# A second x tile in two parts, one value slice split later, one gate division later, and a rotation table made on GpSimd

**Profiler page.** One profiled execution on the slowest core, in us unless ns is written; L12 is line 12 of the kernel. 1 busy time (PEld: TensorE's weight loads), 2 busy tenths in 40 slices (PEclk: granted clock), 3 DMA queues, 4 the chain that ended last, 5 costly groups with the idle time before them and its releaser, 6 DMA issues.

```text
span 193.3 us, 3124 instructions; the slowest of 8 cores (191.6 to 193.3 us)
## 1 busy us (share of the span) xinstructions
PE 186.4 (96%) x1063; PEld 159.9 (83%) x1063; DVE 150.2 (78%) x264; ACT 133.1 (69%) x252; POOL 70.9 (37%) x98
## 2 busy tenths in 40 slices
PE   6979999999999999998999999999999999999992
PEld 3658888888999999986788888899999988878892
DVE  5538797931998899899899985898998974496941
ACT  5257686711886888898999455599888985653920
POOL 4000000043535520100000099999999996320000
PEclk9999999999999999999999999999999999999998
DMA  6999999999999999837211530279797823689111
GB/s 174 212 319 311 334 332 321 259 216 243 312 307 303 312 297 312 233 79 152 61 54 54 165 59 0 72 189 130 172 258 184 141 69 109 184 167 301 56 54 54
DMA packets 22527, 36.54 MB, mean 189 GB/s; under 512 B 2208, under 2 KB 9120, under 8 KB 22512
## 3 DMA queue, kind: packets, MB, share of 16 engines
q1 hardware_dynamic: 21360, 32.16, 61.6%
q10 hardware_dynamic: 1152, 4.19, 6.9%
HBM read 35.78 MB, written 0.57 MB: 188 GB/s over the span
## 4 chain that ended last, share of the span: by engine, by line
PE 42%; POOL 23%; DVE 19%; ACT 5%; DMA 5%; issue 4%; SPq 1%; POOLq 0%; ACTq 0%
PE ps L1300 11%; PE ps L1298 11%; PE ps L1299 11%; POOL w_low L680 9%; DMA hT_loaded<-stream_d 5%; DVE w_low L990 4%; PE ps L1360 4%; DVE KTA L1099 3%; POOL w_high L679 3%; POOL OT L687 2%; POOL late_ht L680 2%; POOL w_low L679 1%; ACT w_high L752 1%; ACT x_rows L836 1%; POOL late_ht L679 1%
## 5 line engine op out<-in xcount | busy, mean ns | idle before, releaser
L1298 PE MATMUL ps<-w_high,hT 128*128 128x512 f32 (+1 forms) x161 | 56.8, 353 | 0.6 <-DVE x_rows L1122 0.6
L1300 PE MATMUL ps<-w_low,hT 128*128 128x512 f32 (+1 forms) x161 | 55.9, 347 | 0.0
L1299 PE MATMUL ps<-w_high,hT 128*128 128x512 f32 (+1 forms) x161 | 55.9, 347 | 0.0
L990 DVE TENSOR_TENSOR w_low<-w_loaded,w_high 128x512 fp32r<-128x512 f32 x57 | 37.0, 693 | 7.3 <-ACT w_high L752 7.2
L752 ACT ACTIVATE w_high<-w_loaded 128x512 fp32r<-128x512 f32 x57 | 33.4, 625 | 9.5 <-PE ps L1300 4.8
L1298 PEld LDWEIGHTS ps<-w_high,hT 128*128 128x128 f32 x161 | 30.5, 189 | 4.4 <-DVE w_low L990 0.9
L1300 PEld LDWEIGHTS ps<-w_low,hT 128*128 128x128 f32 x161 | 30.4, 189 | 3.9
L1299 PEld LDWEIGHTS ps<-w_high,hT 128*128 128x128 f32 x161 | 30.5, 189 | 3.6
L679 POOL CAST w_high<-w_loaded 128x512 fp32r<-128x512 f32 (+1 forms) x17 | 9.1, 538 | 52.4 <-DMA w_loaded<-stream_d 41.7
L680 POOL TENSOR_TENSOR w_low<-w_loaded,w_high 128x512 fp32r<-128x512 f32 (+1 forms) x17 | 21.8, 1283 | 1.4
L1221 DVE TENSOR_TENSOR PT<-ps,PT 128x512 fp32r<-128x512 f32 (+1 forms) x32 | 18.4, 617 | 4.1 <-ACT PT L930 4.1
(11 more groups left out here) (212 smaller groups left out, 385.1 us busy)
## 6 DMA issues: line engine op xcount, KB each, us to landing
w_loaded<-stream_d SPq DMA_DIRECT2D x48, 256.0 KB, 11.0
x_rows<-x_rows_d ACTq DMA_DIRECT2D x8, 512.0 KB, 8.4
hT_loaded<-stream_d SPq DMA_DIRECT2D x7, 512.0 KB, 12.5
w_loaded<-w_out_d SPq DMA_DIRECT2D x13, 256.0 KB, 3.4
w_loaded<-w_pgate_d SPq DMA_DIRECT2D x13, 256.0 KB, 3.8
U<-strip_scratch SPq DMA_DIRECT2D x8, 216.0 KB, 6.9
w_loaded<-stream_d SPq DMA_DIRECT2D x8, 128.0 KB, 12.2
U<-strip_scratch SPq DMA_DIRECT2D x8, 128.0 KB, 7.3
```

The lines of the kernel that those rows point to most:

```text
L990: dv.tensor_tensor(low(s), loaded(s), high(s).bitcast(F32), ALU.subtract).then_inc(w_lo_dve, 1)
L1298: pe.matmul(dst, lhs[0], rhs[0], start=first, stop=False, skip_group_check=skip)
L1299: pe.matmul(dst, lhs[1], rhs[0], start=False, stop=False, skip_group_check=skip)
L1300: return pe.matmul(dst, lhs[0], rhs[1], start=False, stop=last, skip_group_check=skip)
```

**Starting point.**

| | before |
|---|---|
| three runs, us | 194.24, 195.32, 195.17 (median 195.17) |
| profiled execution, us | 195.07 |
| its span, slowest core | 193.3 us (all cores 191.6 to 193.3) |
| TensorE busy | 186.4 us, 96% |
| VectorE busy | 150.2 us, 78% |
| ScalarE busy | 133.1 us, 69% |
| GpSimd busy | 70.9 us, 37% |
| DMA, share of 16 engines until 70 us | 0.84 to 1.01 |

**Task.**

```python
h = rms_norm(x, ln_g[i])                      # x (1, 1024, 1024)
proj = h @ w_in[i]
qa, ka, va, ga, qb, kb, vb, gb = jnp.split(proj, list(SPLITS), axis=-1)
...
ya = mixture_of_dilations(qa, ka, va, rel_bias).reshape(B, S, D_A)       # 8 heads of 64
...
kb = apply_rope(rms_norm(kb.reshape(B, S, N_KV_B, HEAD_DIM), kn_b[i]), cos, sin)
yb = gqa_dense_blocks(qb, kb, vb)                                        # 8 heads, 2 of keys
y = jnp.concatenate([ya * jax.nn.silu(ga), yb * jax.nn.silu(gb)], axis=-1)
x = x + y @ w_out[i]
x = x + (p[i] @ w_ple[i]) * jax.nn.sigmoid(x @ w_pgate[i])
```

**Modification.** The second tile of x (k = 1) is also loaded, converted and used in two halves, with its weight slice between them. The high and low part of `S_VA` are made behind the PSUM copies of step 7 in place of at the end of step 6. The third of the four gate divisions on GpSimd is made in unit 13 in place of 11. The table `tab_k`, used by the dense keys' rotation, is made by GpSimd after its slices of the projection in place of by VectorE in `tables`.

```diff
@@ -175,6 +175,19 @@
 STATS = {0: (0, 1), 3: (1, 4), 5: (4, MT + 1)}
 
 
+HALVED = 2
+
+
+def halves(k):
+
+    return ((0, 512), (512, SEQ)) if k < HALVED else ((0, SEQ),)
+
+
+def x_parts_before(k):
+
+    return min(k, HALVED) + k
+
+
 def stream_pieces():
 
 
@@ -182,8 +195,10 @@
     for s in range(1, S_OUT):
         _, k, c0, n, _ = SLICES[s]
         if s < S_GATES and c0 == KA:
-            pieces.append(("x", k, 0, SEQ))
+            pieces.append(("x", k, 0, halves(k)[0][1]))
         pieces.append(("w", s, c0, n))
+        if s < S_GATES and c0 == KA and k < HALVED:
+            pieces.append(("x", k, 512, 512))
     return pieces
 
 
@@ -327,8 +342,8 @@
         ident_in = sem("ident_in")
         warm_set = sem("warm_set")
         bias_in = sem("bias_in")
-        tables_in = sem("tables_in")
-        x_in = [sem(f"x_in{k}") for k in range(KT)]
+        tables_in, tab_k_set = sem("tables_in"), sem("tab_k_set")
+        x_in = [[sem(f"x_in{k}_{h}") for h in range(len(halves(k)))] for k in range(KT)]
         xn_in = [sem(f"xn_in{i}") for i in range(ROW_BUFFERS)]
         xn_sq = sem("xn_sq")
         x_first = [sem(f"x_first{i}") for i in range(2)]
@@ -600,9 +615,12 @@
                         if c == 0:
                             load_slice(0)
                     continue
-                if c0 == KA:
-                    sp.dma_start(x_raw(k, 0, SEQ), piece("x", k, 0)).then_inc(x_in[k], 16)
-                load_slice(s)
+                for h, (t0, t1) in enumerate(halves(k) if c0 == KA else ()):
+                    sp.dma_start(x_raw(k, t0, t1), piece("x", k, t0)).then_inc(x_in[k][h], 16)
+                    if h == 0:
+                        load_slice(s)
+                if c0 != KA:
+                    load_slice(s)
             for s in range(S_GATES, STEPS[1].stop):
                 load_slice(s)
             for dst, src, arrived in constants:
@@ -715,6 +733,12 @@
                 if by_pool(s):
                     split_slice(s)
 
+            gp.wait_ge(tables_in, 32)
+            for t, (tab, odd) in enumerate(((0, 0), (1, 1), (1, 0), (0, 1))):
+                ins = gp.tensor_tensor(tab_k[:, t], cs[:, tab],
+                                       gains[:, 3, odd::2].unsqueeze(1).broadcast_to([P, MT, HD // 2]), ALU.mult)
+            ins.then_inc(tab_k_set, 1)
+            gp.wait_ge(tab_k_set, 1)
             gp.wait_ge(xn_sq, MT)
             gp.wait_ge(w_lo_pool, KT)
             gp.memset(VAT[HD:, LAST_M].bitcast(F32), 0.0).then_inc(va_zero, 1)
@@ -731,8 +755,8 @@
                     gate_heads(u // 4 - 1)
                 if u == NB - 1:
                     zero_pad(2)
-                if u % 4 == 3 and u < UNITS - 1:
-                    divide_gate(u // 4)
+                if u in (3, 7, UNITS - 3):
+                    divide_gate(min(u // 4, 2))
                 if u == 0:
                     zero_pad(0)
                 if u == 8:
@@ -778,14 +802,17 @@
                         if c == 0:
                             hi_slice(0)
                     continue
-                if col == KA:
+                for h, (t0, t1) in enumerate(halves(k) if col == KA else ()):
                     act.wait_ge(gain_set, 1)
-                    act.wait_ge(x_in[k], 16)
-                    act.activation(x_part(0, k, 0, SEQ), x_raw(k, 0, SEQ), ACT.Copy, scale=gT[:, k:k + 1])\
+                    act.wait_ge(x_in[k][h], 16)
+                    act.activation(x_part(0, k, t0, t1), x_raw(k, t0, t1), ACT.Copy, scale=gT[:, k:k + 1])\
                         .then_inc(x_hi, 1)
+                    if h == 0:
+                        hi_slice(s)
                 if s == S_GATES - 2:
                     load_rows(0)
-                hi_slice(s)
+                if col != KA:
+                    hi_slice(s)
             for step in range(2):
                 for s in by_act(STEPS[step]):
                     hi_slice(s)
@@ -862,6 +889,7 @@
                     act.activation(rstd, msx, ACT.Sqrt).then_inc(x_root, 1)
                 if step == KT - 1:
                     keys_out()
+                    hi_slice(S_VA)
                     item_high(item_at(step))
                     act.wait_ge(rstd_ready, 1)
                     gates_out()
@@ -877,8 +905,6 @@
                     item_rooted(item_sum_at(step))
                 if item_at(step) is not None and step != KT - 1:
                     item_high(item_at(step))
-                if step == KT - 2:
-                    hi_slice(S_VA)
                 for m in SQUARES.get(step, ()):
                     square_rows(m)
                 for m in SQUARES.get(step, ()):
@@ -1002,10 +1028,7 @@
                                         in1=gains[:, 1], op0=ALU.mult, op1=ALU.mult)
                 link(dv.tensor_scalar(gains[:, 2], gains[:, 2], -float(HD) ** 0.5, None, ALU.mult))
                 for t, (tab, odd) in enumerate(((0, 0), (1, 1), (1, 0), (0, 1))):
-                    dv.tensor_tensor(tab_q[:, t], cs[:, tab, 0], gains[:, 2, odd::2], ALU.mult)
-                    ins = dv.tensor_tensor(tab_k[:, t], cs[:, tab],
-                                           gains[:, 3, odd::2].unsqueeze(1).broadcast_to([P, MT, HD // 2]),
-                                           ALU.mult)
+                    ins = dv.tensor_tensor(tab_q[:, t], cs[:, tab, 0], gains[:, 2, odd::2], ALU.mult)
                 link(ins)
 
             def bias_table():
@@ -1023,9 +1046,8 @@
             dv.wait_ge(gain_set, 1)
             for s in range(S_GATES):
                 _, k, col, _, _ = SLICES[s]
-                for c in range(col == KA and (2 if k == 0 else 1)):
-                    c0, c1 = (512 * c, 512 * c + 512) if k == 0 else (0, SEQ)
-                    dv.wait_ge(x_hi, k + 1 + (c if k == 0 else 1))
+                for c, (c0, c1) in enumerate(halves(k) if col == KA else ()):
+                    dv.wait_ge(x_hi, x_parts_before(k) + c + 1)
 
                     def x_low(dst, c0, c1):
                         return dv.scalar_tensor_tensor(out=dst, in0=x_raw(k, c0, c1), scalar=gT[:, k:k + 1],
@@ -1035,9 +1057,9 @@
                     if c1 == SEQ:
                         link(x_low(hT[:, k, SEQ:SEQ + HD], SEQ - HD, SEQ))
                     x_low(x_part(1, k, c0, c1), c0, c1).then_inc(x_lo, 1)
-                    if k == 0 and c == 0:
-                        lo_slice(0)
-                if s:
+                    if c == 0:
+                        lo_slice(s)
+                if col != KA:
                     lo_slice(s)
             for step in range(2):
                 for s in by_act(STEPS[step]):
@@ -1135,6 +1157,7 @@
 
             def dense_keys():
                 kb = rawKB[:, :, :, :].rearrange("p m h d -> p (m h) d")
+                dv.wait_ge(tab_k_set, 1)
                 dv.wait_ge(kb_root, 1)
                 link(dv.reciprocal(ssk, ssk))
                 link(dv.tensor_tensor(kb, kb, ssk.rearrange("p m h -> p (m h)").unsqueeze(2)
@@ -1151,6 +1174,7 @@
                     item_normed(7)
                 if step == KT - 1:
                     values_out()
+                    lo_slice(S_VA)
                 if item_sum_at(step) is not None and step < KT:
                     item_sums(item_sum_at(step))
                 if step == 6:
@@ -1178,8 +1202,6 @@
                     item_normed(item_sum_at(step))
                 if item_at(step) is not None and step != KT - 1:
                     item_low(item_at(step))
-                if step == KT - 2:
-                    lo_slice(S_VA)
                 if step in STATS and step:
                     row_stats(*STATS[step])
                 if step == KT:
@@ -1350,10 +1372,10 @@
                 for part_x, part_w in ((0, 0), (1, 0), (0, 1)):
                     for m in range(TILES_A):
                         if part_x + part_w == 0 and m % 4 == 0:
-                            pe.wait_ge(x_hi, k + 2 if k else m // 4 + 1)
+                            pe.wait_ge(x_hi, x_parts_before(k) + min(m // 4 + 1, len(halves(k))))
                             pe.wait_ge(w_hi, split_count(s))
                         if part_x and m % 4 == 0:
-                            pe.wait_ge(x_lo, k + 2 if k else m // 4 + 1)
+                            pe.wait_ge(x_lo, x_parts_before(k) + min(m // 4 + 1, len(halves(k))))
                         if part_w and m == 0:
                             wait_split(pe, s)
                         if m < LAST_M:
@@ -1369,7 +1391,7 @@
                     slice_by_parts(s)
                     continue
                 if c0 == KA:
-                    pe.wait_ge(x_lo, k + 2)
+                    pe.wait_ge(x_lo, x_parts_before(k) + 1)
                 wait_split(pe, s)
                 project(s, range(TILES_A) if c0 == KA else (0,), {KA: 0, QA: 6, QB: 7}[c0])
 
```

**Effect.** The edit cost 1.6% of the run time.

| | before | after |
|---|---|---|
| time of the compared runs, us | 194.24 to 195.32 | 197.38, 198.20 |
| ratio, 95% interval | | 1.0159 (1.013 to 1.0188) |
| span of the slowest core, us | 193.3 | 195.6 |
| spans of all cores, us | 191.6 to 193.3 | 193.5 to 195.6 |
| mean granted clock by core | 0.997 to 1.000 | 0.991 on five cores, 0.999 to 1.000 on three |

The change made the kernel slower by 1.6%, about 3.1 us. In the two profiled executions the slowest cores differ by 2.3 us (195.6 against 193.3 us), less than 3.1 us; the slowest core before lay 0.9 us above the median of its execution.

A forecast was written before the change was run, and what follows sets the result against it. TensorE was taken to bound the kernel, busy for 186.4 of 193.3 us. Terms: -1.2 + 0.95 + 0.2 - 0.2 = -0.25 us, or about 194.8 us, between 193.9 and 195.7.

The forecast's parts named there:

- TensorE's first gap closes, 1.2 us: At the second tile of x, halves remove nearly all of TensorE's 1.1 us wait and idle time around it: 1.2 us gained.
- The table on GpSimd falls into idle time; 0.2 us for interference: The table's four products fill GpSimd's idle time next to busy VectorE; 0.2 us lost as they get in each other's way.
- What VectorE is freed of ends in its wait for the strip products: Moving the table frees VectorE of 1.7 us at 56 us, but VectorE idles 1.1 us for the strip product right behind.
- The value slice starts 0.95 us later: At the first value slice, VectorE makes the low part behind all four copies, so TensorE starts late: 0.95 us lost.
- The later gate division gives 0.2 us: Moving it takes 0.57 us from GpSimd's chain ahead of its sum, worth the 0.2 us that TensorE waited.
- The strongest way to the other side: DMA, near saturation until 70 us, eats the first gain while the value slice still comes 0.95 us late: 195.9 us.

**Why the prediction was wrong.**

The main cause of the slowdown is that the table which the change moves to GpSimd runs beside VectorE where VectorE has no time to spare: VectorE loses 2.1 us there on every core, and TensorE then waits 1.9 us for it ahead of transposes. The high and low part of the first value slice, made later, delay that slice by another 0.95 us. Together the two leave TensorE idle for more than half of the 4 us ahead of the slice, and on most cores its clock then falls for some 3 us, which costs 1.6 us more. The measured time is 1.0159 of before, about 3.1 us more; the forecast was 0.25 us less.

**TensorE's first gap closes, 1.2 us.** The direction was right and the size was that of one core. The slowest core of the profile, on which the forecast rested, waited 1.1 us for the second tile; three of the eight waited nothing for it. TensorE's second strip product (for the table of position biases, at 62 to 63 us) started 1.0 us earlier over cores in the changed kernel, and 0.5 to 0.6 us earlier in the four kernels made from it. Two kernels without the halves had it 0 and 0.2 us earlier, so the halves give some 0.5 us, and 1.0 at most. With the table and the value slice both put back, the halved tile and the later gate division together made the kernel 0.8 us faster (0.9958, 0.9934 to 0.9982).

**The table on GpSimd falls into idle time; 0.2 us for interference.** This is the step that failed. GpSimd was idle there, but VectorE was 94% busy from 70 to 86 us and had nothing to spare. Two of the rotation's operations and two low parts took 4.23 us where they had taken 2.14, and the stretch from VectorE's second to its third strip sum grew from 8.51 to 10.60 us. The term was 0.2 us and is 2.1. With the table alone put back on VectorE the stretch was 8.52 us again and the cores took 192.2 us (median) in place of 193.7, the median of the cores whose clock had not fallen; with the table alone moved in the kernel before, they took 194.3 in place of 192.4. The price could have been bounded from the trace before. On core 7, where GpSimd's last cast and low part of 128x256 ran (69.25 to 70.66 us), two of VectorE's operations of 128x256 took 0.62 and 0.85 us, and their neighbours of the same size 0.42 and 0.43: some 0.6 us lost. Beside an earlier low part of GpSimd (59.90 to 62.03 us) one of VectorE's operations of 128x512 took 1.00 in place of 0.69 us: 0.3 us lost. The table is four products of 128x256, which makes an estimate of 1.2 to 2.5 us from these rows.

**What VectorE is freed of ends in its wait for the strip products.** Right: with the table moved alone, that wait was 2.4 us in place of 0.8 (medians over cores). One core of the kernel before was otherwise: on core 4 VectorE was late for the first strip sum and TensorE waited 1.2 us for it.

**The value slice starts 0.95 us later.** Right to 0.02 us: from the third strip sum to the slice it is 16.78 in place of 15.83 us. Two consequences were missing. Some 0.3 to 0.6 us come back behind the slice's start: with the slice late the stretch from there to the end took 103.7 us in place of 104.2 in the changed kernel, 103.8 in place of 104.1 in the changed kernel with the table put back, and 103.9 in place of 104.5 in the kernel before. And TensorE, busy for 1.57 in place of 3.30 us of the 4 us ahead of the slice, went to 1.2 GHz for some 3 us on five of eight cores, which took 105.4 us from the slice to the end in place of 103.7. Five products in the wait that nobody reads kept the clock at 1.00 on all eight cores and took those 1.6 us away. Neither part of the change does this as often by itself: over all executions the mark of the fall, a mean clock of 0.99, was on 14 of 26 cores with both, on four of 28 with the late slice alone in the kernel before and on none of 28 with the table alone. The prediction had no term for the clock, and since the slowest core makes the time, one such core is enough.

**The later gate division gives 0.2 us.** TensorE's wait for GpSimd's sum, 0.2 us on six of eight cores before, is gone on all. But it was also gone with the value slice made late alone and the division left in its place, so that the change's own trace does not show what the division gives. With table and value slice back as they were and only the halves and the division changed, no core had the wait, and the stretch from slice to end was 0.4 us shorter than before; the division was never moved by itself, so that its share is inferred.

**Together.** For a core at full clock: −1.0 + 2.1 + 0.95 − 0.7 (what comes back behind the slice) = +1.35 us, against 193.7 − 192.4 = 1.3 measured. With the fall of the clock it is +2.8 to 3.0, as on the five cores with a span of 195.2 us. The strongest way to the other side that was named, late DMA that eats the first gain, did not happen: the lead was there at 62 us and was lost on VectorE at 69 to 73 us. Its 195.9 us was also a little low by the prediction's own terms, which give 195.07 + 0.95 + 0.2 − 0.2 = 196.0 us.

What stays open is what decides which cores fall to the lower clock. All eight cores of the changed kernel were busy for 1.55 to 1.58 us of the 4 us ahead of the slice, and five fell. With the table put back and with the slice late alone TensorE was busy for 2.4 us of the same stretch on the profiled cores, and two of 38 and four of 28 cores fell over all executions.

**What to carry to other kernels.**

An idle GpSimd is not free room: before an elementwise operation is moved there, look at what VectorE does in the stretch in which it will run, and price it at what both engines then take, not at what one of them is spared. A place in the trace where the two already run side by side shows that price. Read the wait that a change is to remove on every core, since the slowest core's may be an outlier. Where TensorE already waits twice within a few microseconds, any further wait should be priced with a possible fall of its clock, and a few idle products in the wait show by one run whether that price is being paid.

**What the runs showed of the hardware.**

- Beside GpSimd's float32 products, VectorE's float32 operations with two SBUF inputs slowed down: 128x256 went from 0.42 to 0.97 us and 128x512 from about 0.65 to 1.2 us, while GpSimd took 0.93 to 1.20 us for each 128x256. The stretch with the table took VectorE 10.58 to 10.62 us on every core compared of four kernels, against 8.49 to 8.52 in the others.
- GpSimd can be the one that loses more. On core 7 before, GpSimd's low part of 128x256, begun at 59.90 us, took 2.13 us, while VectorE's two low parts beside it took 1.27 us together, as elsewhere, and its next operation 1.00 in place of 0.69; GpSimd's low part begun at 69.87 us took 0.79 us, and there VectorE's operations took 0.62 and 0.85 in place of 0.42.
- The clock fell to 1.2 GHz although no single wait of TensorE close ahead of it was over 1.5 us. The lower level held from 91.0 to 94.4 us on the core shown and cost 1.6 us.
- The moment at which ScalarE starts on the second tile of x differs by 1.75 us between cores of the same execution before (9.64 to 11.39 us). The core that starts first also ends first (191.6 us) and the one that starts last ends last (193.3); core 4, at 9.92, still ends at 193.2, after a wait of 1.2 us for VectorE's first strip sum.
